# Three of four gate chunks of the first block computed as three passes of rounded halves, with the weight ring in another order

## The chip, the cores and the metric

The kernel runs on one core of a Trainium2 chip. The metric is the time of one execution on the device, in microseconds (us), as the median of several runs; lower is better. All intermediate results stay in the core's on-chip memory; weights stream in from device memory as units of 1 MB.

## What is computed

A first transformer-like block with conditioning, a spatial gating branch, a neighbourhood attention branch and a mixture of 64 experts, and then two layers of a second block, on 256 tokens of width 1024 in float32. The change touches the gates of the first block, `gate_a` and `gate_b`, which are four chunks of 512 columns of one projection:

```python
h = modulate(rms_norm(x, norm_mix_g), sh_mix, sc_mix)
p_in = h @ w_in + b_in
u = gelu(p_in[..., COL_U:COL_V]);  v = gelu(p_in[..., COL_V:COL_TQ])
...
gate_a = jax.nn.sigmoid(p_in[..., COL_GA:COL_GB])     # 1024 columns
gate_b = jax.nn.sigmoid(p_in[..., COL_GB:IN_WIDTH])   # 1024 columns
tiny = tiny_attention(...) @ tiny_w_o
o_a = spatial_gating(u, v, tiny, sgu_ln_g, sgu_ln_b, sgu_w_s, sgu_b_s)
o_b = neighbourhood_attention(...)
merged = gate_a * (o_a @ w_up_a) + gate_b * (o_b @ w_up_b)
x = x + g_mix * (merged @ w_out)
```

## The kernel before

Work is written out by hand, one instruction stream for each engine, with semaphores between them. PE (TensorE) multiplies, DVE (VectorE) and ACT (ScalarE) move results out of the eight PSUM banks and do the elementwise work, SP (SyncE) issues the loads of weights, and POOL (GpSimd) issues the loads of rows (biases, norm gains, `tiny_w_o`).

**Tiling.** The 256 tokens are TT = 2 tiles of 128, the width is KT = 8 tiles of 128, and output columns go in chunks of 512. A chunk of weights is 1024 x 512 and comes as two units of 1 MB; each unit fills one of the nine slots of `weight_ring`. `plan()` gives every unit its slot and, from the slot's previous owner, the job whose end the load waits for: `units.take` notes the owner, `freed_by` the job that is last to read it. SP issues the loads strictly in that order (`load`, L735), so a load that waits holds up all behind it.

**Two ways to multiply.** `token_major` (L939) multiplies float32 by float32: 8 matmuls of 128x512 for one tile of tokens, 16 for a chunk; each of them stands in the trace as two records. `token_split` (L957) takes both factors as the sum of an upper half rounded to fp32r and the rest, the lower half, and runs three passes (`PASSES`: upper by upper, upper by lower, lower by upper): 24 matmuls for a tile of tokens, 48 for a chunk, each one record. The upper half of a unit is a copy on ACT (`first_high`, L1647), the lower half a subtraction on DVE into `ring_low` (`first_low`, L2081), 128x2048 each. The list `FIRST_SPLIT` names the units of the first block that are split, and `FIRST_UPPER` where each upper half lies: a number below 9 is a slot of `ring_low`, a larger one an offset in `first_upper`.

**The stage in question.** After the neighbourhood attention (the loop over `NA_QUADS`, up to some 210 us) PE runs the loop over `GATES`: chunk ("ga", 0), two matmuls `na_norms` (L1166), chunk ("ga", 1), two matmuls `spread` (L1172), ("gb", 0), two `spread`, ("gb", 1), four `spread`. It then waits for `sgu_landed` and runs `gating` (L1195, L1197), which needs the normed `v_` (`v_norm`, L2218 and L2221, on DVE, counted by `v_normed`) and `w_tiny`, and then `token_split` on the units of `w_up_a`, `w_up_b` and `w_out` (upa, upb, wo). DVE adds the bias to each result (`biased_out`, L2077), ACT takes sigmoids over whole tiles (L1725). POOL loads `x` again, `w_tiny`, the norm rows `ln_g` and `ln_b`, four rows of `b_ada` and `ffn_g` once the attention is over, and the bias of each chunk two chunks ahead.

**After it** come the 64 experts, in pairs, with gate and up weights in ring slots 0 to 5 and down weights in slots 8, 7 and 6 at first (`wait_slot` waits for `last_jobs` of the slot), and then the second block in a loop over two layers.

Of the kernel before, what the change touches and what calls it, by code (L numbers as in the profile page):

```python
# [7 lines left out]
ALU = mybir.AluOpType  # L8
# [156 lines left out]
def plan():  # L165
# [82 lines left out]
    units.slots = list(range(SLOTS))  # L248
    units.at += (SLOTS - 1 - units.at) % SLOTS
# [26 lines left out]
    units.at += (2 - units.at) % SLOTS  # L276
# [142 lines left out]
def build(nc, a):  # L419
    banks, units, freed_by, sources, order, last_jobs = plan()  # L420
    ctx = ExitStack()
    with ctx:
# [33 lines left out]
        with nc.sbuf_tensor("below_inputs", [P, 8192], F32), nc.sbuf_tensor("input_split", [P, 18944], F32R) as input_split:  # L456
            pass
# [57 lines left out]
        hl = [input_split[:, at:at + KT * S].rearrange("p (k t) -> p k t", k=KT) for at in (16896, 0)]  # L515
        nqs = split[:, 14336:16384].rearrange("p (w g t) -> p w g t", w=2, g=4)
# [6 lines left out]
        ffn_g, w_tiny = area(18432, D), area(19456, D)  # L523
        na_r = area(20480, TT, CHUNK)
# [116 lines left out]
        def upper(key, it):  # L641
            if key in FIRST_SPLIT:
                at = FIRST_UPPER[FIRST_SPLIT.index(key)]
                return ring_low[:, at, :] if at < SLOTS else first_upper[:, at - 10240:at - 10240 + SLOT]
# [200 lines left out]
        def _(pool):  # L845
# [29 lines left out]
            for i, (col, n, _) in enumerate(pieces):  # L875
                if i == 8:
# [3 lines left out]
                    pool.dma_start(w_tiny[0:TINY, :], a["tiny_w_o"]).then_inc(sem("sgu_landed"), 16)  # L880
                    pool.dma_start(ln_g, bcast("sgu_ln_g", 0, D)).then_inc(sem("sgu_landed"), 16)
                    pool.dma_start(ln_b, bcast("sgu_ln_b", 0, D)).then_inc(sem("sgu_landed"), 16)
                    for v, at in enumerate((2, 5, 4, 3)):
                        pool.dma_start(rows[:, v, :], bcast("b_ada", at * D, D)).then_inc(sem("rows_landed"), 16)
                    pool.dma_start(ffn_g, bcast("norm_ffn_g", 0, D)).then_inc(sem("rows_landed"), 16)
                if i >= 2:
# [17 lines left out]
        def _(pe):  # L904
# [39 lines left out]
            def token_split(key, left, t, units_, kts, it, between=None):  # L944

                if not isinstance(left, tuple):
                    left = left[:, 0], left[:, 1]
# [1917 lines left out]
```

## Time and profile before

| | us |
|---|---|
| median of 3 runs | 1672.85 (1669.48 to 1673.49) |
| the profiled execution | 1673.72 |
| its span, first to last instruction | 1671.9 |
| PE busy | 1612.7, 96% of the span |
| DVE busy | 842.9, 50% |
| ACT busy | 596.6, 36% |
| POOL busy | 27.7, 2% |

The profiled execution took 1673.72 us, 1.8 us more than its span, and 0.9 us more than the median of the runs. Each row of a timeline or of the chain begins with the time since the start of the span. A busy share is an average over stages: how near an engine is to being late is read from the stage, by what it waits for and who waits for it. "us to landing" counts from the issue of a transfer until all of it has arrived.

### The profile page before, as it was taken

The numbers are of one execution on the slowest core, as the hardware profiler recorded it, in microseconds if no ns is written. First come the engines' busy times: TensorE is split into PE (matmuls) and PEld (weight loads), VectorE is DVE, ScalarE is ACT, GpSimd is POOL, SyncE is SP. The second block draws the span as 40 slices with busy tenths as digits, with TensorE's granted clock in tenths as the row PEclk, the third lists the DMA queues.
The fourth block names the chain that finished last, engine by engine and source line by source line (L and its number), as shares of the span: only waits on it lengthen the run. The fifth ranks groups of instructions, "written<-read, shape, count | busy, mean of one in ns | idle before, by whom it ended". The sixth has DMA issues, their size and how long they took to land.

```text
span 1671.9 us, 21860 instructions
## 1 busy us (share of the span) xinstructions
PE 1612.7 (96%) x9158; PEld 1144.0 (68%) x9159; DVE 842.9 (50%) x1186; ACT 596.6 (36%) x815; POOL 27.7 (2%) x48
## 2 busy tenths in 40 slices
PE   5999999999999999999999999999999999999998
PEld 2975545874444444444447877799998877799997
DVE  3639825753222222222227765865447684865454
ACT  2504432321111111111124666444343565644432
POOL 0200010000000000000000000000000000000000
PEclk8999999999999999999999999999999999999999
DMA  9956874556999999999984435456445542555540
GB/s 357 235 198 239 308 274 176 196 201 258 421 421 421 420 421 421 421 421 421 421 323 145 153 116 198 144 187 213 166 153 200 177 150 103 201 178 200 165 163 25
DMA packets 148434, 418.55 MB, mean 250 GB/s; under 512 B 6977, under 2 KB 55249, under 8 KB 123313
## 3 DMA queue, kind: packets, MB, share of 16 engines
q1 hardware_dynamic: 126048, 271.19, 44.8%
q10 hardware_dynamic: 17568, 127.93, 18.4%
q0 software_dynamic: 4720, 18.03, 3.7%
q8 instruction: 74, 1.21, 0.3%
q14 instruction: 24, 0.19, 0.0%
HBM read 416.07 MB, written 2.95 MB: 251 GB/s over the span
## 4 chain that ended last, share of the span: by engine, by line
PE 90%; DVE 5%; ACT 2%; issue 1%; SPq 1%; DMA 1%; DVEq 0%; ACTq 0%
PE bank L957 20%; PE bank L1309 14%; PE bank L1603 12%; PE bank L1320 7%; PE bank L1553 6%; PE bank L1291 4%; PE bank L939 4%; PE bank L1330 4%; PE bank L972 3%; PE bank L908 3%; PE bank L1133 3%; PE bank L1574 3%; DVE ring_low L2494 1%; SPq L735 1%; DMA weight_ring<-in_w_ada 1%
## 5 line engine op out<-in xcount | busy, mean ns | idle before, releaser
L2494 DVE TENSOR_TENSOR ring_low<-weight_ring,high_ring 128x2048 fp32r<-128x2048 f32 x92 | 207.9, 2287 | 59.9 <-ACT high_ring L1822 59.5
L1309 PE MATMUL bank<-weight_ring,arena 128*64 128x512 f32 x800 | 232.1, 592 | 0.7 <-DVE arena L2414 0.7
L957 PE MATMUL bank<-high_ring,split 128*128 128x512 f32 x608 | 201.5, 406 | 0.2 <-DVE split L2501 0.2
L957 PE MATMUL bank<-ring_low,split 128*128 128x512 f32 x448 | 180.8, 404 | 0.0
L1309 PEld LDWEIGHTS bank<-weight_ring,arena 128*64 128x64 f32 x800 | 74.5, 137 | 150.2 <-issue 150.2
L1822 ACT ACTIVATE high_ring<-weight_ring 128x2048 fp32r<-128x2048 f32 x92 | 171.6, 1905 | 10.5 <-PE bank L957 5.9
L1603 PE MATMUL bank<-split,ring_low 128*128 128x256 f32 x576 | 162.6, 282 | 0.0
L1603 PE MATMUL bank<-split,high_ring 128*128 128x256 f32 x832 | 148.9, 281 | 0.0
L957 PEld LDWEIGHTS bank<-high_ring,split 128*128 128x128 f32 x608 | 117.7, 194 | 33.2 <-issue 3.4
L1603 PEld LDWEIGHTS bank<-split,high_ring 128*128 128x128 f32 x832 | 128.8, 189 | 0.7
L1320 PE MATMUL bank<-weight_ring,arena 128*64 128x512 f32 x400 | 120.5, 598 | 0.6 <-DVE arena L2414 0.6
L2473 DVE SCALAR_TENSOR_TENSOR arena<-bank,cols,arena 128x256 f32<-128x256 f32 x33 | 16.0, 484 | 193.0 <-ACT arena L1790 193.0
L1309 PE MATMUL bank<-arena 128*64 128x512 f32 x256 | 112.5, 592 | 0.0
L2488 DVE TENSOR_TENSOR split<-bank,split 128x512 fp32r<-128x512 f32 x66 | 45.6, 691 | 125.9 <-ACT split L1804 125.9
L1603 PEld LDWEIGHTS bank<-split,ring_low 128*128 128x128 f32 x576 | 108.8, 189 | 0.0
L957 PEld LDWEIGHTS bank<-ring_low,split 128*128 128x128 f32 x448 | 86.0, 192 | 17.8
L1804 ACT ACTIVATE split<-bank 128x512 fp32r<-128x512 f32 x66 | 39.4, 597 | 146.0 <-PE bank L1320 146.0
L1790 ACT ACTIVATE arena<-bank 128x256 f32<-128x256 f32 x33 | 12.7, 384 | 209.0 <-PE bank L1309 209.0
L1291 PEld LDWEIGHTS bank<-routed 128*128 128x128 f32 x544 | 66.7, 190 | 27.4 <-issue 27.4
L908 PE MATMUL bank<-const,arena 128*128 128x128 f32 (+1 forms) x530 | 75.9, 282 | 6.8 <-DVE arena L2755 3.0
L1320 PEld LDWEIGHTS bank<-weight_ring,arena 128*64 128x64 f32 x400 | 34.4, 136 | 68.6 <-issue 68.6
L2785 DVE TENSOR_TENSOR arena<-arena,bank 128x256 f32<-128x256 f32 x44 | 18.5, 420 | 122.0 <-ACT arena L1965 122.0
(327 smaller groups left out, 2796.5 us busy)
## 6 DMA issues: line engine op xcount, KB each, us to landing
weight_ring<-in_w_in SPq DMA_DIRECT2D x62, 1024.0 KB, 8.2
weight_ring<-in_w_e_gate SPq DMA_DIRECT2D x49, 1024.0 KB, 9.2
weight_ring<-in_w_e_up ACTq DMA_DIRECT2D x46, 1024.0 KB, 13.7
weight_ring<-in_w_e_down ACTq DMA_DIRECT2D x46, 1024.0 KB, 13.0
weight_ring<-in_w_ada SPq DMA_DIRECT2D x24, 1024.0 KB, 11.7
weight_ring<-in_w_ffn_gate SPq DMA_DIRECT2D x22, 1024.0 KB, 5.5
weight_ring<-in_w_ffn_up SPq DMA_DIRECT2D x22, 1024.0 KB, 8.1
weight_ring<-in_w_ffn_down SPq DMA_DIRECT2D x22, 1024.0 KB, 6.1
```

Of the source, the lines that this page charges most:

```text
L908: return nc.tensor.transpose(dst, src, k("ident")[0:m, 0:m])
L939: last = mm(bank(key)[:, 0:cols_], left[:, n, t * P:(t + 1) * P], wv[:, j, :], start=(n == 0), stop=(n == kts * len(units_) - 1))
L957: last = mm(bank(key)[:, :], left[a_][:, n, t * P:(t + 1) * P], wv[b_][:, j, :], start=(n == 0 and i == 0), stop=(n == kts * len(units_) - ...
L972: last = mm(bank(key)[:, s_ * S:(s_ + 1) * S], halves(uk, CHUNK, it)[a_][:, n % 4, f * P:(f + 1) * P], right[b_][:, n, :], start=(n == 0 a ...
L1291: last = mm(down_banks[j][:, s_ * QUAD * CAP:s_ * QUAD * CAP + n], h2s[:, part, t, kt, :], onehot[:, q % 2, t, 0:n], start=(t == 0 and par ...
L1309: last = mm(hidden_bank[side * CAP:(side + 1) * CAP, :].rearrange("p (j n) -> p j n", n=FF), xgT[:, p // 2 % 2, kt, at:at + CAP], hidden_u ...
L1320: last = mm(down_banks[n][side * CAP:(side + 1) * CAP, :], hidT[:, p % 2, at:at + CAP], down_unit(e % DOWN_UNITS)[:, f, n * CHUNK:(n + 1) ...
L1330: last = mm(y_bank(n, t)[:, :], sent[:, p % 3, t * P:(t + 1) * P], ys[:, part, n * CHUNK:(n + 1) * CHUNK], start=False, stop=(p == PAIRS a ...
L1553: last = mm(bank(key)[:, :], fh[:, (2 * d + f) % 4, a_, t * P:(t + 1) * P], wv[b_][:, f, n * CHUNK:(n + 1) * CHUNK], start=(d == 0 and f = ...
L1603: last = mm(bank(key)[:, j * S:(j + 1) * S], wv[a_][:, kt, f * P:(f + 1) * P], xs[:, b_, kt, :], start=(kt == 0 and i == 0), stop=(kt == K ...
L1822: A(upper(key, layer), ring[:, units.place[key][0], :], ACT.Copy).then_inc(sem("high_ready"), 1)
L2494: V.tensor_tensor(lower(key), ring[:, units.place[key][0], :], upper(key, layer), ALU.subtract)\
```

## The change

- `FIRST_SPLIT` gets the six units of the chunks ("ga", 1), ("gb", 0) and ("gb", 1). PE computes these three chunks with `token_split`; ("ga", 0) stays with `token_major`. ACT makes six more upper halves and DVE six more lower halves.
- The input of these chunks, `hT[:, 0]`, is split once more into `hx`: a copy on ACT and a subtraction on DVE, 128x2048 each. PE waits for `gate_input_low` ahead of ("ga", 1).
- The upper halves lie in slots of `ring_low` that hold nothing at that time, and one in `gate_upper`, which lies where `gb` will be written. Since the halves occupy slots, `plan()` notes other owners for slots 4, 5, 0 and 7 and takes the slots for upa, upb and wo in the order 8, 1, 2, 5, 3, 0, 4, 6, 7.
- `hx` lies where `ffn_g`, `w_tiny` and `na_r` were, so these move. `w_tiny` now shares its place with `ln_g`: POOL loads it only when both tiles of `v_` are normed (`v_normed`), and PE waits for it with a semaphore of its own, `w_tiny_landed`. `ln_g` and `ln_b` share the place of `na_r` and are loaded once `na_norms` has read it.
- The split of ("upa", 0, 0) moves ahead of the last gate chunk.

```diff
-    units.slots = list(range(SLOTS))
-    units.at += (SLOTS - 1 - units.at) % SLOTS
+    units.owner[4] = ("upa", 0, 0)
+    units.owner[5] = ("win", "gb", 0, 1)
+    units.owner[0] = units.owner[7] = ("win", "gb", 1, 1)
+    units.slots, units.at = [8, 1, 2, 5, 3, 0, 4, 6, 7], 0
...
+FIRST_SPLIT += [("win", name, n, half) for name, n in GATES[1:] for half in range(2)]
...
-FIRST_UPPER = [18432, 14336, 6, 7, 8, 28416, 20480, 24576, 10240, 22528, 12288, 24576, 20480, 10240, 22528, 12288]
+FIRST_UPPER = [18432, 14336, 6, 7, 8, 28416, 7, 2048, 4, 5, 7, 0, 4, 24576, 10240, 22528, 12288, 24576, 20480, 10240, 22528, 12288]
...
+        hx = [input_split[:, at:at + KT * S].rearrange("p (k t) -> p k t", k=KT) for at in (10240, 12288)]
...
-        ffn_g, w_tiny = area(18432, D), area(19456, D)
-        na_r = area(20480, TT, CHUNK)
+        ffn_g, w_tiny = area(8192, D), area(4096, D)
+        na_r = area(4096, TT, CHUNK)
...
+            pool.wait_ge(sem("v_normed"), TT)
+            pool.dma_start(w_tiny[0:TINY, :], a["tiny_w_o"]).then_inc(sem("w_tiny_landed"), 16)
...
             for i, (name, n) in enumerate(GATES):
+                if i == 1:
+                    pe.wait_ge(sem("gate_input_low"), 1)
                 for t in range(TT):
-                    token_major((name, n, t), hT[:, 0], t, both(("win", name, n)), 4)
+                    if i == 0:
+                        token_major((name, n, t), hT[:, 0], t, both(("win", name, n)), 4)
+                    else:
+                        token_split((name, n, t), hx, t, both(("win", name, n)), 4, 0)
...
-            pe.wait_ge(sem("sgu_landed"), 64)
+            pe.wait_ge(sem("sgu_landed"), 48)
+            pe.wait_ge(sem("w_tiny_landed"), 16)
...
+                if name == "v":
+                    act.wait_ge(sem("ada_summed"), NA_QUADS)
+                    first_high("win", "ga", 1, 0)
+                    first_high("win", "ga", 1, 1)
+            wait_full(act, ("ga", 0, 1))
+            first_high("win", "gb", 0, 0)
+            first_high("win", "gb", 0, 1)
...
-                    wait_full(act, ("nrm", 1))
+                    wait_full(act, ("ga", 1, 1))
+                    first_high("win", "gb", 1, 0)
+                    first_high("win", "gb", 1, 1)
+                    wait_full(act, ("gb", 0, 1))
                     first_high("upa", 0, 0)
```

How it moves instructions on DVE, from the end of the attention to the norm of the first tile of `v_`. In these rows L2081 (L2115 after the change) is a lower half, L2077 (L2111) a bias added, L2249 (L2287) the product with the attention's norms, L2212 (L2246) the statistics of `v_`, L2218 (L2252) the first half of `v_norm`. Before:

```order
L2207 RECIPROCAL cols<-cols 128x32 [waits bank_free5,bank_free6,bank_free4,bank_free3]
L2077 TENSOR_TENSOR arena<-bank,arena 128x512 [waits bias_landed0,bank_full5]
L2077 TENSOR_TENSOR arena<-bank,arena 128x512 [waits bias_landed0,bank_full6]
L2249 TENSOR_TENSOR arena<-arena,bank 128x4x128 [waits bank_full2]
...
L2253 TENSOR_SCALAR cols<-cols 128x1
L2077 TENSOR_TENSOR arena<-bank,arena 128x512 [waits bias_landed1,bank_full3]
...
L2218 SCALAR_TENSOR_TENSOR arena<-arena,cols 128x1024 [waits sgu_landed,vector_step]
L2221 SCALAR_TENSOR_TENSOR arena<-arena,cols 128x1024 [waits vector_step]
L2077 TENSOR_TENSOR arena<-bank,arena 128x512 [waits bias_landed0,bank_full3]
```

And now:

```order
L2241 RECIPROCAL cols<-cols 128x32 [waits bank_free5,bank_free6,bank_free4,bank_free3]
L2277 TENSOR_TENSOR input_split<-arena,input_split 128x2048 [waits gate_input_high]
L2115 TENSOR_TENSOR ring_low<-weight_ring,ring_low 128x2048 [waits first_high_ready]
L2111 TENSOR_TENSOR arena<-bank,arena 128x512 [waits bias_landed0,bank_full5]
L2115 TENSOR_TENSOR ring_low<-weight_ring,gate_upper 128x2048 [waits first_high_ready]
L2111 TENSOR_TENSOR arena<-bank,arena 128x512 [waits bias_landed0,bank_full6]
...
L2291 TENSOR_SCALAR cols<-cols 128x1
L2115 TENSOR_TENSOR ring_low<-weight_ring,ring_low 128x2048 [waits first_high_ready] x2
...
L2255 SCALAR_TENSOR_TENSOR arena<-arena,cols 128x1024 [waits vector_step]
L2115 TENSOR_TENSOR ring_low<-weight_ring,ring_low 128x2048 [waits first_high_ready] x2
L2111 TENSOR_TENSOR arena<-bank,arena 128x512 [waits bias_landed0,bank_full3]
```

The input's lower half and two lower halves stand ahead of and between the biases of the first chunk, two stand ahead of the biases of the second, and two ahead of those of the third.

On ACT, from the end of the attention to the sigmoids of `ga`; L1711 (L1732) is the gelu of `v_` and `u_`, L1713 (L1743) the square root for `v_norm`, L1725 (L1755) the sigmoid, L1647 (L1667) an upper half. Before:

```order
L1711 ACT_TABLE_LOAD [waits bank_free2]
L1711 ACTIVATE arena<-arena 128x1024 [waits bank_free2] x4
L1713 ACT_TABLE_LOAD
L1713 ACTIVATE cols<-cols 128x2 [waits v_var]
L1725 ACT_TABLE_LOAD [waits bank_free3]
L1725 ACTIVATE arena<-arena 128x1024 [waits bank_free5]
L1725 ACTIVATE arena<-arena 128x1024 [waits bank_free4,bank_free6]
L1647 ACTIVATE first_upper<-weight_ring 128x2048 [waits weights_landed8,bank_full0]
```

And now:

```order
L1726 ACTIVATE input_split<-arena 128x2048
L1732 ACTIVATE arena<-arena 128x1024 [waits bank_free2] x2
L1667 ACTIVATE ring_low<-weight_ring 128x2048 [waits weights_landed8,ada_summed]
L1667 ACTIVATE gate_upper<-weight_ring 128x2048 [waits weights_landed0]
L1732 ACTIVATE arena<-arena 128x1024 [waits bank_free2] x2
L1667 ACTIVATE ring_low<-weight_ring 128x2048 [waits weights_landed1,bank_full6]
L1667 ACTIVATE ring_low<-weight_ring 128x2048 [waits weights_landed2]
L1743 ACT_TABLE_LOAD
...
L1667 ACTIVATE ring_low<-weight_ring 128x2048 [waits weights_landed3,bank_full4]
L1667 ACTIVATE ring_low<-weight_ring 128x2048 [waits weights_landed6]
L1667 ACTIVATE ring_low<-weight_ring 128x2048 [waits weights_landed8,bank_full4]
```

Seven copies of 128x2048 are new ahead of the sigmoids of `gb`, and the one of ("upa", 0, 0) now waits for the end of ("gb", 0) and not for `na_norms`.

On POOL, from the end of the attention. Before:

```order
L879 DMA x<-in_x 128x2x1024 [waits bank_free7]
L880 DMA arena<-in_tiny_w_o 64x1024
L881 DMA arena<-in_sgu_ln_g 128x1024
L882 DMA arena<-in_sgu_ln_b 128x1024
L884 DMA arena<-in_b_ada 128x1024 x4
L885 DMA arena<-in_norm_ffn_g 128x1024
```

And now:

```order
L889 DMA x<-in_x 128x2x1024 [waits bank_free7]
L891 DMA arena<-in_b_ada 128x1024 x4
L892 DMA arena<-in_norm_ffn_g 128x1024
L895 DMA arena<-in_sgu_ln_g 128x1024 [waits bank_full0]
L896 DMA arena<-in_sgu_ln_b 128x1024
L899 DMA arena<-in_b_in 128x512 [waits bank_free6]
L899 DMA arena<-in_b_in 128x512 [waits bank_free4]
L903 DMA arena<-in_tiny_w_o 64x1024 [waits v_normed]
```

`w_tiny`, which was second in this group, is now the last transfer ahead of PE's `gating`, and `ln_g` and `ln_b` are issued after `na_norms`.

On SP the rows stay the same; what changes is what they wait for. The three loads wo 00, 01 and 10, which waited for chunks of gates, now stand behind one wait for the end of the job ("upa", 0, 1); the first load of expert 0 waits for ("upb", 1, 1) where it waited for ("upa", 0, 1); and the gate weights of expert 2 wait for ("wo", 0, 1) where they waited for ("upb", 1, 1).

## Rows read from the trace of the kernel before

**Rows 1.** The page's parts on busy time, span first

```profile
span 1671.9 us, 21860 instructions
PE 1612.7 (96%) x9158; PEld 1144.0 (68%) x9159; DVE 842.9 (50%) x1186; ACT 596.6 (36%) x815; POOL 27.7 (2%) x48
```

**Rows 2.** The chain that ended last, 205 to 345 us: start, us, what

```profile
210.74 13.73 PE bank L939 x32
...
226.39 13.93 PE bank L939 x32
240.32 1.72 PE bank L1172 x4
242.04 13.73 PE bank L939 x32
255.77 1.72 PE bank L1172 x4
257.49 13.73 PE bank L939 x32
271.22 3.43 PE bank L1172 x8
274.65 0.42 PE bank L1195 x2
...
282.48 2.20 DVE ring_low L2081
...
295.73 25.19 PE bank L957 x108
320.93 0.87 PE bank L908 x8
321.80 8.39 PE bank L957 x36
```

**Rows 3.** Busy time by stretch: length, engines (count), granted clock, DMA share, GB/s

```profile
core 0: us, PE busy (x) PEld busy (x) DVE busy (x) ACT busy (x) POOL busy (x), PEclk, DMA share, GB/s
241.87:255.60 13.73, 13.73 (x33) 6.08 (x32) 4.06 (x6) 2.24 (x2) 0.01 (x1) 1.00 0.47 170
331.00:347.80 16.80, 16.80 (x74) 13.57 (x73) 9.07 (x13) 2.24 (x4) 0.00 (x0) 1.00 0.29 99
815.00:845.00 30.00, 30.00 (x156) 14.35 (x154) 7.62 (x17) 5.12 (x10) 0.00 (x0) 1.00 1.01 420
```

**Rows 4.** Timeline of ACT, 184 to 380 us

```profile
211.38 1.28 ACT L1711 ACT_TABLE_LOAD   x1
212.68 3.90 ACT L1711 ACTIVATE arena<-arena 128x1024 f32<-128x1024 f32 x4
230.40 0.20 ACT L1713 ACTIVATE cols<-cols 128x2 f32<-128x2 f32 x1 [12.52 <-DVE cols L2253]
245.65 1.91 ACT L1647 ACTIVATE first_upper<-weight_ring 128x2048 fp32r<-128x2048 f32 x1 [3.45 <-DMA weight_ring<-in_w_up_a]
304.16 5.53 ACT L1647 ACTIVATE first_upper<-weight_ring 128x2048 fp32r<-128x2048 f32 x3 [5.94 <-PE bank L957]
```

**Rows 5.** Timeline of DVE, 184 to 380 us

```profile
244.19 1.28 DVE L2221 SCALAR_TENSOR_TENSOR arena<-arena,cols 128x1024 f32<-128x1024 f32 x1
259.44 1.28 DVE L2221 SCALAR_TENSOR_TENSOR arena<-arena,cols 128x1024 f32<-128x1024 f32 x1
274.78 2.28 DVE L2081 TENSOR_TENSOR ring_low<-weight_ring,first_upper 128x2048 fp32r<-128x2048 f32 x1
313.17 2.28 DVE L2081 TENSOR_TENSOR ring_low<-weight_ring,first_upper 128x2048 fp32r<-128x2048 f32 x1
```

**Rows 6.** Last of the gate units, issued at 205.4: us to landing (end of row)

```profile
weight_ring<-in_w_in SPq DMA_DIRECT2D x1, 1024.0 KB, 27.7
```

**Rows 7.** POOL's transfers from 200 to 420 us: KB, us to landing

```profile
arena<-in_norm_ffn_g POOLq DMA_DIRECT2D x1, 512.0 KB, 20.9
arena<-in_tiny_w_o POOLq DMA_DIRECT2D x1, 256.0 KB, 11.4
arena<-in_w_router POOLq DMA_DIRECT2D x1, 256.0 KB, 4.3
```

**Rows 8.** Loads issued from 303 to 306 us: KB, us to landing

```profile
weight_ring<-in_w_out SPq DMA_DIRECT2D x1, 1024.0 KB, 5.1
weight_ring<-in_w_e_gate SPq DMA_DIRECT2D x1, 1024.0 KB, 7.1
```

**Rows 9.** Timeline of SP, 90 to 900 us, and the chain's first pair of experts

```profile
342.29 0.33 SPq L775 DMA_DIRECT2D weight_ring<-in_w_e_up  x1
...
385.91 7.09 PE bank L1309 x32
...
393.03 14.05 SPq L775 DMA_DIRECT2D weight_ring<-in_w_e_gate  x3
```

More of the change, by code:

```diff
@@ L273, in plan @@
     last_jobs = {s: freed_by[units.owner[s]] for s in units.slots}
-    units.at += (2 - units.at) % SLOTS
+    units.slots, units.at = list(range(SLOTS)), 2
     for r in (main, long, hold, units):
@@ L456, in build @@
         with nc.sbuf_tensor("below_inputs", [P, 8192], F32), nc.sbuf_tensor("input_split", [P, 18944], F32R) as input_split:
+            pass
+        with nc.sbuf_tensor("below_gate", [P, 2048], F32), nc.sbuf_tensor("gate_upper", [P, SLOT], F32R) as gate_upper:
             pass
@@ L643, in upper @@
                 at = FIRST_UPPER[FIRST_SPLIT.index(key)]
+                if at == 2048:
+                    return gate_upper[:, :]
                 return ring_low[:, at, :] if at < SLOTS else first_upper[:, at - 10240:at - 10240 + SLOT]
@@ L885, in _ @@
                     pool.dma_start(ffn_g, bcast("norm_ffn_g", 0, D)).then_inc(sem("rows_landed"), 16)
+                    wait_full(pool, ("nrm", 1))
+                    pool.dma_start(ln_g, bcast("sgu_ln_g", 0, D)).then_inc(sem("sgu_landed"), 16)
+                    pool.dma_start(ln_b, bcast("sgu_ln_b", 0, D)).then_inc(sem("sgu_landed"), 16)
                 if i >= 2:
@@ L944, in token_split @@
             def token_split(key, left, t, units_, kts, it, between=None):
-                if not isinstance(left, tuple):
+                if not isinstance(left, (tuple, list)):
                     left = left[:, 0], left[:, 1]
@@ L1705, in _ @@
                 out(A(na_r[0:4, t, :], bank(("nr", t))[0:4, :], ACT.Copy), ("nr", t))
+            A(hx[0], hT[:, 0], ACT.Copy).then_inc(sem("gate_input_high"), 1)
             for which, (buf, name) in enumerate(((v_, "v"), (u_, "u"))):
@@ L2240, in first_turned_low @@
                                         oas[:, 0][at], ALU.subtract), key)
+            dve.wait_ge(sem("gate_input_high"), 1)
+            V.tensor_tensor(hx[1], hT[:, 0], hx[0], ALU.subtract).then_inc(sem("gate_input_low"), 1)
             for i, (name, n) in enumerate(GATES):
                 for t in range(TT):
+                    if i == 0:
+                        first_low("win", "ga", 1, t)
                     biased_out((name, n, t), (ga, gb)[i // 2][:, t, n * CHUNK:(n + 1) * CHUNK])
@@ L2256, in _ @@
                     last.then_inc(sem("v_var"), 1)
+                    first_low("win", "gb", 0, 0)
+                    first_low("win", "gb", 0, 1)
                 if i:
@@ L2263, in _ @@
                     settle()
-                    dve.wait_ge(sem("sgu_landed"), 64)
+                    dve.wait_ge(sem("sgu_landed"), 48)
                 if i in (1, 2):
                     v_norm(i - 1)
-            first_low("upa", 0, 0)
+                if i == 1:
+                    first_low("win", "gb", 1, 0)
+                    first_low("win", "gb", 1, 1)
+                if i == 2:
+                    first_low("upa", 0, 0)
             row_out(6)
```

3 lines of the change are left out of this document (removed).

## The prediction, on record before the changed kernel ran

> **What bounds the kernel now.** Read the page first: PE is busy for 1612.7 us of a span of 1671.9 us [rows 1], so the question is what PE does in the stage that changes and whether anything else is nearly late there. Then the chain that ended last, between 205 and 345 us [rows 2]: it runs through the gate stage on PE alone, chunk, two small matmuls, chunk, without a step on another engine. The reader is to see two things in it. A gate chunk is 32 records in 13.73 us, that is 16 matmuls of float32 at 0.858 us each. And after the gates PE hands the chain to DVE only once, at 282.48, for a lower half of 2.20 us. The stretches [rows 3] say that PE has the granted clock 1.00 (2.4 GHz) in both ways to multiply, 13.73 of 13.73 us busy in a float32 chunk and 16.80 of 16.80 us with halves, and that DVE works 4.06 us and ACT 2.24 us beside a gate chunk, the transfers less than half of it. So PE sets the pace here, and two other engines have room for halves.
>
> **The three chunks on PE.** With halves, 108 matmuls take 25.19 us and 36 take 8.39 us [rows 2], 0.233 us each; a chunk is 48 of them, 11.20 us. Changing from another kind of matmul to halves costs a little: eight transposes take 0.87 us in the chain where the next matmul follows, and the first matmul after them starts some 0.08 us late by my estimate from the neighbouring starts. So a chunk is 11.28 us for 13.73, a gain of 2.45 us, and three are **7.35 us**. The first of them, at 226.39, is 13.93 us long, 0.2 us of it after the small matmuls ahead; I leave those 0.2 us where they are. The bounds of this term are 3 x (13.73 - 11.20) = 7.6 us with no cost of changing, and 6.6 us if each change cost 0.3 us, a little more than one more matmul.
>
> On the same step a rule of the Trainium skill speaks of a larger gain. TensorE: Matmul & The Clock Gate, Step-by-step, says that a stream of matmuls costs one cycle for each column, 512/2.4 = 213 ns, the weight load being hidden; FP8 and Floating Point Precision, TensorE Precision Notes, gives float32 four passes. By these, estimated, a chunk would fall from 13.65 to 10.24 us and the three would give 10.2 us. The rows agree for float32 (0.858/4 = 0.2145 us a pass) and not for halves (0.233 us), and the sum goes by the rows.
>
> **When PE gets there.** In the times of the span before, the three chunks then start at 226.4, at 226.4 + 0.2 + 11.3 + 1.7 = 239.6 and at 239.6 + 11.3 + 1.7 = 252.6, and `gating` starts at 274.65 - 7.35 = 267.3. Everything added on ACT and DVE costs nothing if it is done by these points. An upper half is 1.9 us [rows 4], a lower half 2.28 us [rows 5]; the split of the input has the same size and I give it the same times.
>
> **Chunk ("ga", 1), at 226.4.** ACT is free at 211.4 [rows 4]. Input 1.9, table load 1.28, half of the gelus (3.90/2), two upper halves 3.8: done at 220.4, gelu of u at 222.4. DVE makes the input's lower half by 215.6, then the two lower halves behind the upper ones, 218.5 to 220.8 and, after a bias of 0.7 us, 221.5 to 223.8. Spare: **2.6 us**. The bias of the first tile comes 3 us later than before; no one waits for it.
>
> **Chunk ("gb", 0), at 239.6.** ACT waits for the end of ("ga", 0) at 224.5, makes two halves by 228.3 and only then loads the table for the square root (1.28 us), ready at 229.6; the square root ran at 230.40 [rows 4], so it is not held up. DVE makes the two lower halves from 230.4 to 235.0. Spare: **4.6 us**.
>
> **Chunk ("gb", 1), at 252.6.** Its last unit is issued at 205.4 and lands 27.7 us later, at 233.1 [rows 6]. ACT has the sigmoids of `ga` first: chunk ("ga", 1) ends at 237.9, its bias at 238.7, the sigmoid at 239.8, the halves at 243.6. DVE ended `v_norm` of the first tile at 245.47, 5.15 us after the end of that chunk [rows 2, 5], so now at 243.1; the lower halves end at about 247.8. Spare: **4.8 us**. The biases of ("gb", 0), due at 245.2, wait till 247.8 behind them; the next taker of their bank is the chunk at 252.6.
>
> **Gating, at 267.3.** It has a new wait, for `w_tiny`, which POOL now issues only when `v_norm` of the second tile is done. That was at 260.72, 4.95 us after the end of ("gb", 0) [rows 2, 5]; now that chunk ends at 250.9 and `v_norm` at 255.9. For its landing the trace gives 4.3 us for a transfer of the same 256 KB on a quiet queue, 11.4 us for this one before, when it was queued behind `x` and five weight units, and 20.9 us for the slowest of POOL's [rows 7]. Beside it now stand three units of upa and upb, issued at 251; with 5.1 us for one unit and 2.0 to 2.6 us for each further one [rows 8] they are in by 262. I take 6 us, nearest to the quiet one: landed at 262, **5.4 us** to spare. The bounds are 260.2 (7 us to spare) and 276.8, which would be a wait of 9.5 us; behind `w_tiny` only the router's weights are queued on POOL, needed long after, and behind PE's wait stands the rest of the kernel. The Trainium skill (DMA: Bandwidth & Descriptors, Anatomy of one DMA — SWDGE) puts such a transfer at 2.0 us plus its bytes at 436 GB/s, 2.6 us as an estimate; the shortest in this trace took 4.3 us, so its figure is too low here, and either leaves the wait hidden.
>
> The lower half of ("upa", 0, 0) leaves its place at 274.78 [rows 5] for some 256 us. Nobody waited for it there, since PE has `gating` from 274.65 on [rows 2], so this gains nothing; it also delays nothing, as it ends at 258.2, and the next bias is due at 258.2 too.
>
> **The ring in another order.** Three units of `w_out` were loaded at 272 and are now issued when ("upa", 0, 1) ends, the time at which the fourth stood at 304.16 [rows 8]. In that clock the first lands at 309.3, its upper half is ready at 311.2 where it was copied at once from 304.16 [rows 4], and DVE takes it up at 313.17 [rows 5]: 2.0 us to spare there, and DVE then idles before the next product, so that it takes some 5 us before PE's chunk of `w_out` is late. The loads of experts 0 to 2 wait longer. One unit more than before stands in front of `w_sh_down` and the down weights from 342.3 on; it pushes them by about 2.6 us (the two loads of [rows 8], issued 0.4 us apart, land 2.4 us apart), and PE starts the first pair of experts at 385.9, over 40 us later [rows 9]. Zero.
>
> **Later.** While the experts run, PE is busy for 30.00 us of 30 and the transfers for 1.01 of the time [rows 3], both full. But the reloads begin when PE has used the first pair, at 393.03 [rows 9], so they move ahead together with PE and the gain lasts. I take 0, with 0 to 1 us lost as the bound.
>
> **The sum** against the profiled execution: 1673.72 - 7.35 = 1666.4 us. The median stands 0.9 us lower, so 1672.85 - 7.35 = **1665.5 us**, 0.44% faster. About 0.3%, 5 us, is what a measurement of this kernel can tell from no change.
>
> **Rivals.** (1) *The halves are late.* The least spare time is 2.6 us ahead of the first chunk, and both halves and biases share DVE. For it: ACT and DVE hand to each other six times in 30 us. Against: their idle time there [rows 3]. If the chunks waited 1 to 2 us each, 1.5 x 3 = 4.5 us would be lost: 1670.0 us.
>
> (2) *w_tiny is late.* One mechanism, at PE's `gating`: it decides as soon as the landing takes longer than 11.4 us. At the 20.9 us of [rows 7] PE waits 9.5 us and the kernel comes out at 1665.5 + 9.5 = 1675.0 us, slower than before. For it: POOL's transfers landed after 10 us and more in this very stage. Against: they were queued behind one another and behind 5 MB of weights, and this one is alone on its queue.
>
> (3) *Halves run at a column per cycle.* Passes of 0.2145 us, as in float32: a chunk is 48 x 0.2145 = 10.3 us, the three give 10.3 us, 1662.6 us. It is the first page's rule made a time. Against it: 0.233 us in more than 150 matmuls of this kind [rows 2].
>
> (4) *The gain is taken back behind the stage*, by `w_out` or by the experts' transfers: 5 us lost, 1670.5 us. Against: the spare times above, and that the reloads are started by PE.
>
> **Chances.** Forecast, 7.35 us or up to 1.5 us less: 0.80. Rival 1: 0.08, half of it still over 5 us faster. Rival 2: 0.04. Rival 3: 0.03. Rival 4: 0.05. Faster by over 0.3%: 0.80 + 0.04 + 0.03 = 0.87; slower by over 0.3% needs rival 2 nearly in full: 0.02; within: 0.11. The forecast's own range is 1665.2 to 1667.5, and with the spread of the runs of before, 4 us, on either side of the median I reach down to 1662.5, which takes in rival 3, and up to 1669.0.
>
> **What the profile will show.** Three stretches of 48 records with halves, 11.2 to 11.3 us each, and no idle time of PE at their starts, or rival 1 is right. PE's `gating` starting at 267.3 with no wait for a transfer, or rival 2. ACT's copy of the first `w_out` unit waiting for its landing, and DVE not waiting for that copy. The experts' first reload at 393.0 - 7.35 = 385.7; if it is later while gating is on time, rival 4. The prediction is wrong if halves cost more than 0.24 us a matmul with `hx`, or if PE idles over 2 us anywhere between 224 and 335 us.

## The result and the profile after

| | before | after |
|---|---|---|
| median, us (runs) | 1669.62 (7) | 1663.78 (7) |
| lowest to highest | 1667.20 to 1673.49 | 1660.61 to 1664.90 |
| ratio after / before | | 0.9955 (95%: 0.9946 to 0.9964) |
| profiled execution, time / span | 1673.72 / 1671.9 | 1663.61 / 1661.8 |

The ratio says 7.5 us less (6.0 to 9.0). The two medians alone differ by 5.8 us, the two spans by 10.1 us. The trace shows what the change itself gave, and why two spans differ by more. First the page and the chain of the changed kernel (start, us, what), which answer to [rows 1], [rows 2] and the first pair of experts of [rows 9].

```profile
span 1661.8 us, 21973 instructions
PE 1599.7 (96%) x9206; PEld 1148.8 (69%) x9207; DVE 858.4 (52%) x1193; ACT 609.8 (37%) x822; POOL 27.7 (2%) x48
```

```profile
207.18 13.73 PE bank L953 x32
220.91 1.91 PE bank L1180 x4
222.82 11.33 PE bank L971 x48
234.15 1.72 PE bank L1186 x4
235.87 11.21 PE bank L971 x48
...
248.79 11.20 PE bank L971 x48
259.99 3.43 PE bank L1186 x8
263.42 0.41 PE bank L1215 x2
...
284.52 25.03 PE bank L971 x108
...
374.53 7.09 PE bank L1329 x32
```

The stage runs from the start of the first gate chunk to the start of `gating`. It took 274.65 - 210.74 = 63.91 us before and takes 263.42 - 207.18 = 56.24 us now: **7.67 us less**. The parts: 13.93 to 11.33, 13.73 to 11.21, 13.73 to 11.20; the small matmuls between them kept their length. The rest of the span's 10.1 us is not the stage: 3.56 us were already gone when it began (207.18 for 210.74), and the lead of 11.38 us that the first pair of experts had (374.53 for 385.91) had shrunk by 1.3 us at the end.

TensorE (PE) waits for none of the halves. It has four waits between 205 and 345 us, of 1.0, 0.7, 0.5 and 0.3 us, and all belong to other steps; the last of them (for what, us in total, times, longest):

```profile
PE bank L1215 <- DVE arena L2322: 0.3, 1, 0.3
```

How near the other engines come is in their timelines. ScalarE's (ACT) copy of the first unit of `w_out`, and then VectorE's (DVE) lower halves in the changed kernel, start, us, work:

```profile
298.12 1.92 ACT L1667 ACTIVATE first_upper<-weight_ring 128x2048 fp32r<-128x2048 f32 x1 [3.29 <-DMA weight_ring<-in_w_out]
```

```profile
217.56 2.28 DVE L2115 TENSOR_TENSOR ring_low<-weight_ring,gate_upper 128x2048 fp32r<-128x2048 f32 x1
226.72 4.48 DVE L2115 TENSOR_TENSOR ring_low<-weight_ring,ring_low 128x2048 fp32r<-128x2048 f32 x2
239.22 4.49 DVE L2115 TENSOR_TENSOR ring_low<-weight_ring,ring_low 128x2048 fp32r<-128x2048 f32 x2
301.86 2.28 DVE L2115 TENSOR_TENSOR ring_low<-weight_ring,first_upper 128x2048 fp32r<-128x2048 f32 x1
```

The lower halves end at 219.84, 231.20 and 243.71, and the chunks that read them start at 222.82, 235.87 and 248.79: 3.0, 4.7 and 5.1 us to spare. The new wait for `w_tiny` is read from POOL's timeline and from the transfers (KB, us from issue to landing):

```profile
252.33 0.53 POOL L903 DMA_DIRECT2D arena<-in_tiny_w_o  x1 [16.61 <-DVE arena L2255]
```

```profile
arena<-in_tiny_w_o POOLq DMA_DIRECT2D x1, 256.0 KB, 6.6
```

It lands at 258.9, 4.5 us ahead of `gating`.

**Where the span's other microseconds are.** The chains of before and of after in the first 60 us, up to the first run of 64 matmuls:

```profile
18.65 15.62 DMA weight_ring<-in_w_ada
34.31 1.65 PE bank L995 x8
35.96 3.52 PE bank L1006 x16
...
42.64 13.43 PE bank L939 x64
```

```profile
18.61 14.22 DMA weight_ring<-in_w_ada
32.87 1.06 PE bank L1009 x8
33.94 1.89 PE bank L1020 x16
...
38.90 13.59 PE bank L953 x64
```

The work is the same in both. A unit of `w_ada` landed 1.4 us earlier, and the 24 matmuls behind it took 2.95 us instead of 5.17, which is 2.2 us; the run of 64 took as long in both. The granted clock (1.00 is 2.4 GHz, 0.50 is 1.2 GHz) goes with the second part. Length of the stretch, the five engines, clock, DMA share and GB/s, of before and of after:

```profile
35.00:42.00 7.00, 4.47 (x24) 3.49 (x16) 2.39 (x8) 2.41 (x5) 0.08 (x1) 0.50 1.03 405
```

```profile
35.00:42.00 7.00, 3.92 (x18) 3.86 (x18) 3.96 (x9) 5.46 (x6) 0.00 (x0) 0.72 1.02 401
```

Neither part belongs to the kernel. In the thirteen profiles of the changed kernel and its variants below, PE takes up that unit at 32.8 to 32.9 us in six and at 34.2 to 34.4 in seven. The same changed kernel, run again (e1 below), had it at 34.30 and started the stage at 209.14 instead of 207.18 us, and e2, whose beginning is that of the changed kernel, at 210.68, as late as before.

Most of the 1.3 us that were lost again lie in one place as well: 16 and 48 matmuls of the second block took 1.98 + 13.21 us from 977.64 on, where they took 1.09 + 12.88 us before and 1.09 + 11.28 us in e1; the granted clock was 0.50 from 977 to 980 us, and 0.90 in the 3 us around the same work before. So a profiled span carries some microseconds that belong to the execution and not to the kernel, and two single spans must not be subtracted; the stage's own length can be.

### The profile page after: what moved, and what is told of

The parts are those of the page before. It is cut to its first block, busy times and chain, and to the rows that moved or that the text cites. A ratio compares the mean times of both kernels' runs of the same rounds, so it can differ in the third digit from the quotient of the medians.

```text
span 1661.8 us, 21973 instructions
## 1 busy us (share of the span) xinstructions
PE 1599.7 (96%) x9206; PEld 1148.8 (69%) x9207; DVE 858.4 (52%) x1193; ACT 609.8 (37%) x822; POOL 27.7 (2%) x48
## 3 DMA queue, kind: packets, MB, share of 16 engines
HBM read 416.07 MB, written 2.95 MB: 252 GB/s over the span
## 4 chain that ended last, share of the span: by engine, by line
PE 89%; DVE 5%; ACT 2%; issue 1%; SPq 1%; DMA 1%; DVEq 0%; ACTq 0%
PE bank L971 21%; PE bank L1329 14%; PE bank L1623 12%; PE bank L1340 7%; PE bank L1573 6%; PE bank L1311 4%; PE bank L1350 4%; PE bank L986 3%; PE bank L922 3%; PE bank L1147 3%; PE bank L1594 3%; PE bank L953 2%; DVE ring_low L2538 1%; SPq L745 1%; PE bank L1484 1%
## 5 line engine op out<-in xcount | busy, mean ns | idle before, releaser
L1340 PEld LDWEIGHTS bank<-weight_ring,arena 128*64 128x64 f32 x400 | 34.4, 136 | 68.6 <-issue 68.6
```

What stands on the lines that cost most here:

```text
L1340: last = mm(down_banks[n][side * CAP:(side + 1) * CAP, :], hidT[:, p % 2, at:at + CAP], down_unit(e % DOWN_UNITS)[:, f, n * CHUNK:(n + 1) ...
```

## The experiments

All of them in one table. "Stage" is as above, in the profiled execution; "from the stage on" is the span less the stage's start, which leaves the beginning out. It still carries the clock of the later stages: from 1363 to 1383 us that was 0.83 in the changed kernel and in e1, and 1.00 in e9 and e10.

| run | ratio to before (95%) | stage starts | stage | from the stage on |
|---|---|---|---|---|
| before | 1 | 210.74 | 63.91 | 1461.2 |
| after | 0.9955 (0.9946 to 0.9964) | 207.18 | 56.24 | 1454.6 |
| e1 after again | 0.9952 (0.9939 to 0.9965) | 209.14 | 56.26 | 1453.8 |
| e2 full precision | 1.0000 (0.9989 to 1.0011) | 210.68 | 63.91 | 1461.5 |
| e3 two chunks | 0.9975 (0.9964 to 0.9986) | 209.19 | 58.79 | 1458.0 |
| e4 rows in halves | 0.9935 (0.9921 to 0.9948) | 207.39 | 53.06 | 1451.4 |
| e5 late halves | 0.9981 (0.9969 to 0.9994) | 207.76 | 61.36 | 1459.6 |
| e6 two passes | 0.9899 (0.9879 to 0.9918) | 207.65 | 46.15 | 1443.7 |
| e7 late tile | 1.0072 (1.0047 to 1.0097) | 207.03 | 60.64 | 1470.2 |
| e8 up_a back | 0.9946 (0.9927 to 0.9965) | 209.14 | 56.29 | 1454.0 |
| e9 e7, TensorE busy | 0.9994 (0.9985 to 1.0003) | 210.01 | 60.55 | 1458.0 |
| e10 e5, TensorE busy | 0.9980 (0.9970 to 0.9991) | 209.04 | 58.82 | 1454.5 |
| e11 e4, start filled | 0.9950 (0.9936 to 0.9963) | 209.42 | 53.07 | 1451.0 |
| e12 e4 again | 0.9942 (0.9928 to 0.9956) | 209.07 | 53.11 | 1451.0 |

### e1 to e3: is it the passes, all of them and nothing else?

> The changed kernel again, beside the others on one chip. In the two profiled executions the stage from the first gate chunk to the gating took 63.91 us before and 56.24 us after; the span before that stage was 3.56 us shorter after, which I put down to the TensorE clock granted in the first 60 us and not to the change. If so, the whole time is 7.4 to 7.9 us under the kernel before (ratio 0.9953 to 0.9956), the stage again 56.2 us, while the start of the stage moves by some us from one execution to the next in either kernel. If the change had made the start earlier, the start would be at 207.2 us again and the ratio 0.9935 or less.

Measured: ratio 0.9952, 8.0 us less; stage 56.26 us, start 209.14. The stage repeats to 0.02 us, the start moved by 1.96 us.

```diff
-                        token_split((name, n, t), hx, t, both(("win", name, n)), 4, 0)
+                        for uk in both(("win", name, n)):
+                            wait_split(pe, uk, 0)
+                        token_major((name, n, t), hT[:, 0], t, both(("win", name, n)), 4)
...
-                V.tensor_tensor(lower(key), ring[:, units.place[key][0], :], upper(key, 0), ALU.subtract)\
+                low = upper(key, 0) if key[:2] in (("win", "ga"), ("win", "gb")) else lower(key)
+                V.tensor_tensor(low, ring[:, units.place[key][0], :], upper(key, 0), ALU.subtract)\
```

> All that the change adds and moves stays (ring order, places, the POOL order, ScalarE's 6 upper halves and VectorE's 6 subtractions, and TensorE still waits for them), but the three chunks read the plain weights in float32 again. The subtraction writes over the upper half instead of over the weights. Theory (only the passes count, the rest is hidden): chunks of 13.73 us, stage 63.9 us, the time of the kernel before within 0.8 us, 7.5 us above the changed one. Rival (moves and ring order have a price or a gain of their own, under or behind the stage): a time off that of before by 1 us or more, in either direction, with the stage at 63.9 us.

The chain of e2:

```profile
210.68 13.73 PE bank L953 x32
...
226.32 13.93 PE bank L953 x32
...
241.97 13.73 PE bank L953 x32
...
274.59 0.42 PE bank L1217 x2
```

Ratio 1.0000, stage 63.91 us, both those of before. Ring order, places, POOL's order, and the work added on ScalarE and VectorE (seven pieces of 2048 columns each, some 13 and 16 us) cost and give nothing that can be measured here; the interval leaves 1.8 us either way, and the span from the stage on differs by 0.3 us from that of before.

```diff
-                    if i == 0:
+                    if i in (0, 3):
                         token_major((name, n, t), hT[:, 0], t, both(("win", name, n)), 4)
...
-                    first_high("win", "gb", 1, 0)
-                    first_high("win", "gb", 1, 1)
...
-                    first_low("win", "gb", 1, 0)
-                    first_low("win", "gb", 1, 1)
```

> Only ga1 and gb0 in three passes; gb1 in float32 again, without halves. Theory (each chunk gives its own 2.5 us and nothing is shared): stage 58.8 us, 2.5 us above the changed kernel, 5.0 us under the one before, ratio 0.9970. Rival (a fixed part of the gain came from elsewhere, so that it isn't a third of the 7.5 us): a loss other than 2.5 us by 1 us or more, for instance 0 if the end of the gates is set by something besides TensorE.

Stage 58.79 us, 2.55 above the changed kernel; ratio 0.9975, 4.2 us under before (5.0 expected, 2.3 to 6.0 by the interval). In the stage, one chunk is worth one third of the gain. Behind the stage this profile lost 1.5 us more: the first 24 matmuls with halves after `gating` took 7.07 us instead of 5.61, at a granted clock of 0.80 and 0.77 between 280 and 288 us, and TensorE had not waited longer than 0.35 us in the 14 us before. Why the clock fell there stays open.

### e6: what would be next?

```diff
-                        token_split((name, n, t), hx, t, both(("win", name, n)), 4, 0)
+                        token_split((name, n, t), hx, t, both(("win", name, n)), 4, 0, passes=PASSES[:2])
```

> The three gate chunks run two of their three passes (the product of the lower half of the weights by the upper half of the input is left out or the other cross product, so the output is not the reference's); all else as in the changed kernel. Chunks of 32 x 0.2335 = 7.5 us instead of 11.2, up to 11.2 us less in sum. Theory (TensorE is the path only as far as the next release allows; the tile of the tiny output weights is issued by POOL after VectorE's second normalisation and lands 4.3 to 6.6 us later): the last gate chunk ends at about 252 on the changed kernel's clock and the gating then waits until 255 to 258 for that tile, so that the gain is 5.5 to 8.5 us of the 11.2, stage 48 to 51 us. Rival (nothing else is near): the whole 11.2 us, stage 45.0 us. Rival (VectorE's halves bound the chunks): gaps ahead of gb0 and gb1.

What it leaves out is the last of the three products, the input's lower half by the weights' upper half, so its result is less exact and it serves as an experiment only. Timeline of TensorE, the second and the third of the chunks:

```profile
232.33 7.74 PE L971 MATMUL bank<-ring_low,input_split 128*128 128x512 f32 x32
...
242.65 7.73 PE L971 MATMUL bank<-ring_low,input_split 128*128 128x512 f32 x32 [0.86 <-DVE arena L2111]
```

10.1 us of the 11.2 were gained. My theory named the wrong next wait: the tile of `w_tiny` was not late. Its issue follows the normalisation on VectorE, which follows the chunks, so it moved ahead with them; it landed 4.9 us after its issue at 247.19, 1.7 us ahead of `gating`. What came too late was VectorE: TensorE waited 0.86 us ahead of the last chunk for a bias (L2111), which frees the bank of that chunk and stands behind its two lower halves. In the changed kernel that bias ends at 244.31, 4.5 us ahead of the chunk, so this is what a next step in the chunks would meet first.

### e5 and e7: what a wait of TensorE costs

```diff
-                    first_high("win", "ga", 1, 0)
-                    first_high("win", "ga", 1, 1)
-
             wait_full(act, ("ga", 0, 1))
+            first_high("win", "ga", 1, 0)
+            first_high("win", "ga", 1, 1)
```

> One move on ScalarE: the two upper halves of ga1 are made after the first gate chunk has ended on TensorE (behind both pairs of gelus), about 7 us later than in the changed kernel. It prices the first rival of the prediction (halves late). Theory (a late half costs the path exactly its lateness, the matmuls behind it keep their speed): chunk end at T, upper of 1.86 us, lower of 2.3 us, so the first unit is ready at T + 4.2 us, where TensorE wants it at T + 1.9: a gap of 2.3 us ahead of ga1 and 0.2 to 0.5 us inside it for the second unit; stage 58.7 to 59.2 us, 2.5 to 3.0 us above the changed kernel. Rival (VectorE's statistics and the halves of gb0 behind it are pushed too, and TensorE waits again at gb0): 3.5 to 6 us. Rival (the gap is hidden): 0.

The gap came out as worked out, 2.51 us ahead of the chunk. But the stage is 5.12 us longer than the changed kernel's, and the ratio of 0.9981 stands 4.3 us above it. The chain, and the stretches from the gap on:

```profile
223.47 2.30 DVE ring_low L2115
225.91 13.93 PE bank L971 x48
...
241.56 11.21 PE bank L971 x48
```

```profile
224.00:226.00 2.00, 0.09 (x1) 0.12 (x1) 2.00 (x2) 2.00 (x2) 0.75 (x2) 0.67 1.05 397
226.00:228.00 2.00, 2.00 (x5) 1.61 (x6) 2.00 (x2) 2.00 (x2) 0.00 (x0) 0.50 0.99 363
...
230.00:232.00 2.00, 2.00 (x7) 1.59 (x6) 1.93 (x5) 0.15 (x1) 0.01 (x1) 0.63 0.46 111
232.00:234.00 2.00, 2.00 (x10) 1.61 (x9) 1.93 (x6) 0.20 (x1) 0.00 (x0) 1.00 0.06 20
```

The granted clock fell to 0.50 (1.2 GHz) while TensorE stood still, and came back some 5 us into the next chunk, which took 13.93 us instead of 11.33. VectorE's later halves were in time: there is no second gap. So the theory's part on the gap held and its part on the matmuls behind it did not. This is one profiled execution, and the fall of the clock does not come at a fixed time: behind a wait of 3.1 us at 34.3 us, the same eight matmuls took 1.07 us in e1 and 1.93 in e11.

```diff
             pool.wait_ge(sem("v_normed"), TT)
+            wait_full(pool, ("gb", 1, 1))
             pool.dma_start(w_tiny[0:TINY, :], a["tiny_w_o"]).then_inc(sem("w_tiny_landed"), 16)
```

> One wait added on POOL: the tile of the tiny output weights is issued only when the last gate chunk is full, at 3.4 us before the gating starts, instead of 11 us before it. It prices the second rival of the prediction. Theory (its landing takes 4.3 to 6.6 us there and TensorE waits for what is over): 0.9 to 3.2 us above the changed kernel, stage 57.1 to 59.4 us, with a gap ahead of the first gating matmul that a DMA ends. Rival (a landing of some 20 us, as the gain row before): 17 us above. Rival (the page of estimates right, about 2.6 us): no gap.

The landing took 7.1 us, TensorE stood still for 4.35 us, and the kernel came out slower than before: ratio 1.0072, some 19 us above the changed kernel, where 0.9 to 3.2 had been expected. The profile from the stage on shows 15.6 of them; it is one of two executions at 1679 us, the other two took 1684. All four have a mean granted clock of 0.979 to 0.984, where the changed kernel's runs have 0.990 to 0.992. The chain, and the stretches:

```profile
263.32 4.35 issue
267.67 0.77 PE bank L1216 x2
...
292.57 7.21 PE bank L972 x24
```

```profile
265.00:270.00 5.00, 2.33 (x7) 1.68 (x8) 0.00 (x0) 0.00 (x0) 0.00 (x0) 0.54 0.71 212
...
275.00:285.00 10.00, 10.00 (x29) 7.08 (x30) 3.33 (x5) 0.00 (x0) 0.00 (x0) 0.50 0.00 1
285.00:295.00 10.00, 10.00 (x32) 7.52 (x31) 4.90 (x12) 3.59 (x4) 0.00 (x0) 0.50 0.01 2
295.00:300.00 5.00, 5.00 (x23) 4.07 (x22) 2.18 (x2) 1.32 (x1) 0.00 (x0) 0.89 0.00 0
```

Here the clock stayed at 0.50 for some 30 us, through all of `gating`. A pair of its matmuls took 0.72 us; it is 0.42 in the changed kernel. From the start of `gating` to the long run of halves it is 32.98 us (267.67 to 300.65), against 21.10 (263.42 to 284.52): 11.9 us behind a wait of 4.35.

### e9 and e10: the wait without the idle engine

```diff
+            keep_busy(("sg", 0, 0), 5)
             pe.wait_ge(sem("w_tiny_landed"), 16)
```

> e7 with TensorE kept busy in its gap: five float32 matmuls of the identity by 512 columns (0.857 us each, 4.3 us, into the bank that the gating overwrites) stand ahead of the wait for the tile, which was 4.35 us in e7. In e7 the granted clock fell to half during that gap and stayed there until 297 us. Theory (the gap's length costs the path itself, and the rest of e7's loss is the clock that follows an idle TensorE): the gating starts at the same distance from the first gate chunk as in e7 (60.6 to 61.0 us), the clock stays at 1.00, a pair of gating matmuls takes 0.42 us again instead of 0.72, and the kernel is 4.4 to 4.8 us above the changed one instead of 18. Rival (the slow matmuls of e7 come from the late tile or from the DMA beside them, not from the gap): again 15 us or more above.

`keep_busy(key, n)` issues n float32 matmuls of 512 columns into a bank that is overwritten afterwards. The chain of e9; a float32 matmul leaves two records:

```profile
266.25 4.29 PE bank L998 x10
...
271.04 0.42 PE bank L1219 x2
```

`gating` starts 60.55 us after the stage's start, as late as in e7 (60.64), but at full clock (1.00 from 266 to 292 us); from the stage on the kernel takes 1458.0 us for e7's 1470.2. Five matmuls whose result is thrown away are worth 12 us. By the whole times e9 is 7 us above the changed kernel (ratios 0.9994 and 0.9952, uncertain by 1.5 and 2.2 us), more than the 4.4 to 4.8 expected but not clearly so; its stage is 4.3 us longer. Its transfer, 7.1 us again, and the transfers beside it are those of e7, so they are not what made e7's matmuls slow.

```diff
                     na_norms(1)
+                    keep_busy(("ga", 1, 0), 3)
```

> The same filler in the gap of e5: three such matmuls (2.57 us) ahead of ga1, where TensorE waited 2.51 us for the lower half. Theory: ga1 starts where it did in e5, runs at full clock (11.3 to 11.5 us instead of 13.9), stage 58.8 to 59.1 us, 2.6 to 2.9 us above the changed kernel; e5 was 5.1 above in its stage. Rival (the slow chunk of e5 came from VectorE and ScalarE being late for its second unit): stage 61 us again.

Stage 58.82 us, 2.58 above the changed kernel, for e5's 61.36; the chunk behind the filler ran in 11.14 us. That is as expected. The whole times don't show it: 0.9980 for e10 and 0.9981 for e5, where 2.5 us should lie between them. The two were measured in different sets of runs, and their intervals leave room for the 2.5 us. The mean granted clock of the ten runs points the expected way, 0.9890 in e5 and 0.9905 in e10 (5.3 us at half clock would be 0.0016 of it, by estimate), but the runs of each spread from 0.987 to 0.993. Whether the clock falls in every execution of e5 as it did in the profiled one stays open.

### e8: the move of up_a

```diff
-                if i == 2:
-                    first_low("upa", 0, 0)
+            first_low("upa", 0, 0)
             row_out(6)
```

> One move on VectorE undone: the lower half of the first unit of up_a goes back behind the last gate chunk's additions, ahead of the last two row additions. Theory: it takes 2.2 us on VectorE, which has little to do there, and up_a's first matmul comes 20 us later, so no change, stage 56.2 us, ratio 0.9955 as the changed kernel. Rival (the row additions behind it come 2.2 us later, hold their banks, and the gating waits for them): up to 2 us more.

Stage 56.29 us, ratio 0.9946 with the expected 0.9955 inside its interval (0.9927 to 0.9965). No effect to be seen.

### e4, e11, e12: a version faster than both

```diff
-                full(mm(bank(("row", i))[:, :], k("ones"), ada[i], start=True, stop=True), ("row", i))
+                mm(bank(("row", i))[:, :], ones_r, row_high[i], start=True, stop=False)
+                full(mm(bank(("row", i))[:, :], ones_r, row_low[i], start=False, stop=True), ("row", i))
...
+                V.tensor_tensor(row_low[i], ada[i], row_high[i], ALU.subtract).then_inc(sem("gate_input_low"), 1)
```

> A step further along the same line: the 8 matmuls that sum the rows (ones times a 512 wide float32 tile, 0.857 us each) run as two passes, ones by the upper halves and ones by the lower halves; ones is exact in rounded form. ScalarE makes 8 upper halves of 512 columns and VectorE 8 lower halves, placed in the same stage. Theory (TensorE's passes are the path, both other engines have 3 to 5 us to spare): 8 x (0.857 - 2 x 0.233) = 3.1 us under the changed kernel, stage 53.1 us, ratio 0.9937. Rival (VectorE, which gets 5.5 us of extra work, becomes late for the halves of gb1 or of the rows): gaps of 0.5 us or more on TensorE ahead of a row or of gb1, stage 54 to 57 us, and a gain of 0 to 2 us.

> e4 once more, beside e11 on one chip, so that the two are compared within one set of runs: ratio 0.9935 again, stage 53.1 us.

Stage 53.06 and 53.11 us, 3.15 us and a little more below the changed kernel (3.1 expected); ratios 0.9935 and 0.9942. By whole times e4 is 2.8 us below e1, which the two intervals alone wouldn't tell from nothing; the stage does. The chain of e12 has the eight row sums in two passes of 0.23 us; of the last four:

```profile
249.15 11.19 PE bank L978 x48
260.34 0.23 PE bank L1193
...
262.18 0.42 PE bank L1223 x2
```

From 260.34 to 262.18 they take 1.84 us, where the changed kernel needs 3.43. With one factor exact in rounded form its lower half is zero, and two passes are the whole product.

```diff
+            wait_bank(pe, ("tiny", 0))
+            for _ in range(3):
+                mm(bank(("tiny", 0))[:, :], k("ident"), x[:, 0, 0:CHUNK], start=True, stop=True)
```

> e4 and, in the first 60 us, three matmuls of the identity by 512 columns of x (2.57 us) where TensorE waits 3.1 us for the transposed input before its first projections; in every profiled run so far the granted clock fell to half about there and stayed so for 5 to 17 us, and the stage started between 207.0 and 210.7 us. Theory (that idle time brings the clock down): no stretch at half clock between 36 and 50 us, stage start at 206 to 207.5 us in the profile, 0.5 to 2 us under e4 beside it (ratio to before 0.992 to 0.993), and less spread between runs. Rival (other idle times before it, where TensorE waits for the rows of w_ada for 17 us in sum, bring the clock down, or the DMAs bound this part anyway): as e4, 0.9935.

Timeline of TensorE in e11:

```profile
30.16 1.07 PE L1016 MATMUL bank<-weight_ring,arena 128*32 128x512 f32 x8 [0.71 <-DMA weight_ring<-in_w_ada]
34.31 1.93 PE L1016 MATMUL bank<-weight_ring,arena 128*32 128x512 f32 x8 [3.09 <-DMA weight_ring<-in_w_ada]
...
39.61 4.71 PE L1047 MATMUL bank<-x,const 128*128 128x512 f32 x6
44.16 10.56 PE L960 MATMUL bank<-weight_ring,arena 128*128 128x192 f32 x64
```

The theory fell. TensorE had stood still for 3.09 us ahead of 34.31, for a transfer, and the eight matmuls there already took 1.93 us for the 1.07 of the same eight at 30.16. The three fillers ran at half clock too, 4.71 us instead of 2.57, and that is more than the wait they were to fill. The 64 matmuls behind them were faster, 10.56 us for 12.20 in e12, but started 2.0 us later. The ratio is 0.9950 against 0.9942 for e12 beside it: no gain. Whether a filler in the earlier gap, the 3.09 us ahead of 34.31, would keep the clock up was not tried.

## Why the prediction missed the time and held for the gain

**The bound.** It read TensorE as the path and every other engine as covered. e2 shows it from one side (all else kept, nothing left of the gain) and e3 from the other (a third of the gain in the stage goes with one chunk).

**The cost of a chunk.** Predicted 11.28 us, of which 0.08 us for changing the kind of matmul; measured 11.21 and 11.20 where the small matmuls stand ahead. The 0.233 us a matmul was exact, the 0.08 us was not there. In the first chunk I left 0.2 us as it was; 0.13 remained (11.33). So the term of 7.35 us was 0.32 us too small: 7.67 in the trace, just above the upper bound of 7.6. Rival 3, a column per cycle, would have been 10.3 us a chunk and is excluded: three chunks here show 0.233 us a matmul. The Trainium skill (TensorE: Matmul & The Clock Gate, Step-by-step) gives one cycle for each column, 213 ns for 512 columns; these matmuls took 9% longer.

**The absolute time: the step that failed.** 1665.5 us was forecast, with 1665.2 to 1667.5 as the forecast's own range, and 1663.78 was measured: 1.4 us below that range, though inside the wider 1662.5 to 1669.0. The step that failed is the base of the sum. I took 1672.85, the median of three runs, as the level of the kernel before, and set only the profiled execution against it, 0.9 us higher. Over 7 runs it was 1669.62, 3.2 us lower, and beside the experiments 1670.57, 1670.21 and 1669.77 over 23, 14 and 23 runs. That the miss is only 1.7 us is in part luck: on the base of 1669.62 the sum gives 1662.3, 1.5 us below the measured median, since these two medians differ by 5.8 us and not by 7.35. The gain itself (7.35 forecast, 7.5 by the ratio, 7.67 in the stage) was far better known than the level. For the profiled execution I forecast 1666.4 and it was 1663.61; 2.8 us lower, and 3.56 us had been won before the stage began, by a transfer that landed earlier and a higher clock, which had nothing to do with the change. The sum had no term for that.

**The spare times.** Forecast 2.6, 4.6 and 4.8 us for the chunks, found 3.0, 4.7 and 5.1. For `w_tiny` 6 us of landing and 5.4 to spare, found 6.6 and 4.5. For `w_out` a first copy that waits for its landing: it does, by 3.29 us, and VectorE takes the unit up at 301.86, 1.8 us after that copy ended, where I had 2.0. The first pair of experts moved from 385.91 to 374.53, 11.38 us, which is 3.56 + 7.67 and 0.15 more, and the experts' first reload moved with it, from 393.03 to 381.65; nothing was taken back there.

**The price of the rivals.** This step was wrong in kind, though the forecast didn't rest on it. For late halves and for a late tile I counted the length of the wait: 1.5 us a chunk, 9.5 us for the tile. e5 and e7 show that a wait of 2.51 us cost 5.1 in the stage and one of 4.35 us cost 16.3 (4.4 in the stage and 11.9 behind), as the granted clock fell to 0.50 while TensorE was idle. e9 and e10 separate the two parts in their traces: with the engine kept busy only the length is left. Rival 2 turns the kernel slower than before not from a wait of 7.4 us on, as my sum had it, but at 4.35 us already; where the limit lies wasn't measured. A landing of 15.5 us instead of 6.6 (4.5 us to spare and 4.35 of waiting) would have been enough to reproduce e7.

## What to carry to other kernels

Where one engine is the path and the others have room, count its passes: trading four float32 passes for three (or two, when a factor is exact in rounded form) gave what the sum of durations said, and the moves around it gave nothing. Price a possible wait of TensorE by more than its length, look at the granted clock behind each gap in the trace, and put matmuls of no use into a gap that can't be closed; behind one, they run at the low clock themselves (e11). To compare two profiles, compare the length of the changed stage and not the spans: the same kernel began this stage anywhere from 207.2 to 209.1 us.

## What the runs showed of the hardware

- A matmul of rounded halves with 512 columns takes 0.233 us back to back, a float32 one 0.858 us, so a pass costs 0.233 us and not 0.2145, which is a quarter of a float32 matmul. Three passes are 18% cheaper than float32, not 25%.
- After an idle time of 2.51 us (e5) and of 4.35 us (e7) the granted clock was 0.50. Behind the first stood matmuls of 512 columns and the clock was back after some 5 us; behind the second stood matmuls of 128 columns, and it came back only after some 30 us, 3 to 4 us into the next run of 512 columns. What decides between the two wasn't separated: the gaps differ in length too. In e3 the clock fell to 0.80 and 0.77 behind 14 us without a wait over 0.35 us, at the end of the matmuls of 128 columns.
- The same transfer of 256 KB from POOL landed after 4.9 us (e6), 6.6 (after) and 7.1 us (e7, e9), with the transfers busy for 0.97, 0.94 and 0.86 to 0.88 of that time; what made the difference wasn't tested.
